# The recurrent stage of a two-block transformer, laid out as a pipeline over heads

**Profile.** One profiled execution on the slowest core, in us unless ns is written; L12 is line 12 of the kernel. 1 busy time (PEld: TensorE's weight loads), 2 busy tenths in 40 slices (PEclk: granted clock), 3 DMA queues, 4 the chain that ended last, 5 costly groups with the idle time before them and its releaser, 6 DMA issues.

```text
span 2550.4 us, 34942 instructions
## 1 busy us (share of the span) xinstructions
PE 2388.2 (94%) x13552; PEld 2035.7 (80%) x13552; DVE 1773.4 (70%) x2025; ACT 1397.6 (55%) x1691; POOL 67.6 (3%) x101
## 2 busy tenths in 40 slices
PE   7999999999999999999989996777999799988999
PEld 6888877888888887888878885556888688855887
DVE  6776787787586678778657755555875677565773
ACT  6555556565465455656546545434654555465652
POOL 2000201000000010000000000000000000000000
PEclk9999999999999999999989998888999899987999
DMA  6655644565555554456545552112655255531553
GB/s 213 192 189 183 181 143 151 165 198 183 190 188 185 191 177 148 142 183 194 184 149 183 195 176 74 61 55 87 198 185 191 87 181 189 176 108 58 191 185 132
DMA packets 344284, 410.53 MB, mean 161 GB/s; under 512 B 7680, under 2 KB 291526, under 8 KB 344048
## 3 DMA queue, kind: packets, MB, share of 16 engines
q1 hardware_dynamic: 339952, 399.30, 47.7%
q0 software_dynamic: 4000, 9.66, 1.6%
q10 hardware_dynamic: 224, 0.07, 0.0%
HBM read 407.80 MB, written 1.20 MB: 160 GB/s over the span
## 4 chain that ended last, share of the span: by engine, by line
PE 72%; DVE 15%; ACT 7%; issue 4%; DMA 1%; SPq 0%; ACTq 0%; DVEq 0%
PE ps L502 44%; PE ps L505 22%; DVE wlo L1491 4%; ACT whi L1011 2%; DVE negm L1578 2%; DVE Lmix L1573 1%; DVE accT L1500 1%; ACT accT L1047 1%; DVE accT L1506 1%; ACT Lmix L1097 1%; PE ps L805 1%; PE ps L804 1%; PE ps L803 1%; DMA raw<-in_w_mem_kv 1%; DVE Lmix L1604 1%
## 5 line engine op out<-in xcount | busy, mean ns | idle before, releaser
L502 PE MATMUL ps<-h,whi 128*128 128x512 f32 x4104 | 1318.4, 402 | 7.0 <-DVE h L1514 6.5
L1491 DVE TENSOR_TENSOR wlo<-raw,whi 128x2048 fp32r<-128x2048 f32 x377 | 863.5, 2292 | 340.5 <-ACT whi L1011 339.4
L505 PEld LDWEIGHTS ps<-h,wlo 128*128 128x128 f32 x4104 | 777.7, 190 | 189.2
L1011 ACT ACTIVATE whi<-raw 128x2048 fp32r<-128x2048 f32 x377 | 721.0, 1914 | 241.5 <-DMA raw<-in_ffn_w_down 166.9
L505 PE MATMUL ps<-h,wlo 128*128 128x256 f32 x4104 | 818.3, 280 | 0.0
L502 PEld LDWEIGHTS ps<-h,whi 128*128 128x128 f32 x4104 | 632.5, 190 | 25.7 <-issue 24.3
L502 PE MATMUL ps<-act,whi 128*128 128x512 f32 x1408 | 441.4, 395 | 0.0
L1047 ACT ACTIVATE accT<-ps 128x512 f32<-128x512 f32 x276 | 163.8, 593 | 439.9 <-PE ps L505 439.4
L1500 DVE TENSOR_TENSOR accT<-ps,accT 128x512 f32<-128x512 f32 x228 | 157.5, 691 | 227.7 <-ACT accT L1047 225.7
L505 PEld LDWEIGHTS ps<-act,wlo 128*128 128x128 f32 x1408 | 264.5, 188 | 62.3
L505 PE MATMUL ps<-act,wlo 128*128 128x256 f32 x1408 | 280.5, 280 | 0.0
(11 more groups left out here) (315 smaller groups left out, 1833.1 us busy)
## 6 DMA issues: line engine op xcount, KB each, us to landing
raw<-in_ffn_w_gate SPq DMA_DIRECT2D x88, 1024.0 KB, 5.2
raw<-in_ffn_w_up SPq DMA_DIRECT2D x88, 1024.0 KB, 5.2
raw<-in_ffn_w_down SPq DMA_DIRECT2D x88, 1024.0 KB, 5.0
raw<-in_w_in SPq DMA_DIRECT2D x30, 1024.0 KB, 5.5
raw<-in_w_gate SPq DMA_DIRECT2D x24, 1024.0 KB, 5.2
raw<-in_w_in_a SPq DMA_DIRECT2D x13, 1024.0 KB, 5.1
raw<-in_w_branch SPq DMA_DIRECT2D x12, 1024.0 KB, 5.0
raw<-in_w_o SPq DMA_DIRECT2D x8, 1024.0 KB, 4.9
```

Of the source, the lines that this page charges most:

```text
L502: mm(dst, whi[:, r, col:col + P], rhs, start=first, stop=False, skip_group_check=True)
L505: return mm(dst[:, 0:SEQ], wlo[:, r, col:col + P], rhs[:, 0:SEQ], start=False, stop=last, skip_group_check=True)
L1011: fn(whi[:, gr % RING, :], raw[:, gr % RING, :], ACT.Copy).then_inc(hi_done, 1)
L1491: v.tensor_tensor(wlo[:, gr % RING, :], raw[:, gr % RING, :], whi[:, gr % RING, :].bitcast(F32), ALU.subtract)\
```

**Starting point.**

| what | value |
|---|---|
| three runs, median (lowest to highest) | 2552.78 us (2549.91 to 2553.7) |
| the profiled execution | 2552.51 us, of which 2550.4 us are the span of the trace |
| busy share of the span: PE, DVE, ACT | 94%, 70%, 55% |
| the recurrent stage, from its first matmul to the first of the output projection | 1518.2 to 1750.9 us |

**Computes.**

```python
proj = h @ w_in_a[l]                     # (256, 1024) @ (1024, 3328)
f = lb[l] + (1.0 - lb[l]) * sigmoid(f_raw)
q = silu(q_raw)
o = hgrn2_recurrence(q, 1.0 - f, i_raw, log(f))      # per head
main = merge_heads(rms_norm_2(o, hgrn_o_gain[l])) * silu(g_raw)
mem_o = memory_attention(qm_raw, ...)    # four small heads, cross attention
x = x + concat([main, mem_o]) @ w_out[l]

# hgrn2_recurrence, for one chunk; c_ is the cumulative sum of log f
decay = exp(where(tri, c_t - c_s, -inf))
scores = einsum('td,sd,tsd->ts', q, k, decay)
o = scores @ v + (q * exp(c_)) @ state
state = exp(c_end) * state + (k * exp(c_end - c_)).T @ v
```

**Patch.** The stage's four engine programs are rewritten around one table of steps, `hgrn_order(s)`, which all engines read. `head_work(z)` gives the heads' steps in an order in which two heads overlap: the turn of a head and its first decay stand between the scores of the head before and its sums. `hD`, `hxk` and `hnat` are doubled by tile or by head parity; `hxq` is gone, since the product with q is written over `hD`.

- Projections use three 256-column matmuls that add into one 256-column place; a slot takes two halves of one bank, and slots alternate between banks 0 and 1. Banks 2 and 3 serve the heads. ACT's copy and DVE's addition fall away; DVE scales straight from the bank. The slot order within a pair becomes f, i, q.
- Scores are made in 64-token blocks: 14 matmuls of 64x64 and one more for the rectangle between the blocks of a tile, plus the 128x128 product between the tiles. DVE masks 448 columns, sums seven pieces with one reduction, and copies two 64x64 pieces.
- The norm goes pair by pair inside the stage (`norm` for pairs 0 and 1), the gating with the slots of g; only pair 2 is left for the end. The output projection begins with the memory tiles (k 6 and 7) and pair 0.

```diff
-    HGRN_STEPS = [3, 4, 5, 6, 7]
-    HEADS_FROM = 4
+    HEADS = 6
+    def head_work(z):
+        j, i = (z - 1) // 6, (z - 1) % 6
+        if z == 0:
+            return [("turn", 0, 0)]
+        if j == HEADS:
+            return [("sums", j - 1, 0), ("norm", HEADS // 2 - 1, 0)] if i == 0 else []
+        w = {0: [("decay", j, 0)], 1: [("sums", j - 1, 0)], 2: [("decay", j, 1)], 3: [("scores", j, 0)],
+             4: [("turn", j + 1, 0)], 5: [("scores", j, 1)]}[i]
...
+        if i == 3 and j in (2, 4):
+            w = w + [("norm", j // 2 - 1, 0)]
+        return w
+    def hgrn_order(s):
...
+        elif s > 5:
+            at_ = {p: [("head", 4 * s - 14 + p)] for p in range(4)}
+        return at_
...
+            def narrow(ks, g, i, rhs):
+                for k in ks:
+                    for nt in range(2):
+                        w = slice(k * SEQ + nt * P, k * SEQ + (nt + 1) * P)
+                        dst = ps[:, 2 * i + nt, 0:SEQ] if i < 2 else ps[:, i % 2, nt * SEQ:(nt + 1) * SEQ]
+                        first = k == 0 and (nt == 0 or i < 2)
+                        mm(dst, whi[:, g % RING, w], rhs[:, k, 0:SEQ], start=first, stop=False, skip_group_check=True)
+                        mm(dst, whi[:, g % RING, w], rhs[:, k, SEQ:], start=False, stop=False, skip_group_check=True)
+                        last = mm(dst, wlo[:, g % RING, w], rhs[:, k, 0:SEQ], start=False, stop=k == KT - 1, skip_group_check=True)
+                return last
...
+                    if arg[0] == 2:
+                        pe.wait_ge(summed, n.e)
+                        for b in (2, 3):
+                            pe.wait_ge(drained[b], n.fill[b])
+                        duo(n.g, n.e, rhs, waits, 6, 6, (6, 7, 0, 1, 2, 3, 4, 5))
...
+                        elif what == "scores":
+                            pe.wait_ge(hx_ready, 2 * hh + t + 1)
+                            fill(6 + t)
+                            for lv in range(7):
+                                for b in (0, HD):
+                                    k_, q_ = hxk[:, t, lv, b:b + HD], hD[:, t, lv, b:b + HD]
+                                    if lv == 6:
+                                        k_, q_ = hk[:, hh, t * P + b:t * P + b + HD], hq[:, hh, t * P + b:t * P + b + HD]
+                                    mm(ps[b:b + HD, 6 + t, lv * HD:(lv + 1) * HD], k_, q_, start=True, stop=True)
...
+                        hooks = {2 * p + 1: (lambda p=p: turn_at(s, p)) for p in range(3)}
+                        narrow_slot(n.g + s, n.e + s, s, h, hooks)
+                        turn_at(s, 3)
```

And on DVE, the part of a head's scores and the loop over slots:

```diff
+                        elif what == "scores":
...
+                            v.tensor_copy(hrect[0:HD, t, :], ps[0:HD, b, 7 * HD:])
+                            v.tensor_tensor(hmul[:, :], ps[:, b, 0:7 * HD], hcst[:, 8 * P:], ALU.mult).then_inc(drained[b], 1)
...
+                            v.tensor_reduce(hdiag[:, t, :], hmul[:, :].rearrange("p (l n) -> p n l", l=7), AX_X, ALU.add)\
+                                .then_inc(hs_half, 1)
+                            dve.wait_ge(hs_half, 2 * hh + t + 1)
+                            last = v.tensor_copy(hrect[HD:, t, :], hdiag[HD:, t, :])
...
                     for s in range(13):
                         split(n.g + s + AHEAD, n.g + s + AHEAD)
+                        for p in range(3):
+                            turn_at(s, p)
+                        if s >= 11:
+                            y_gated(s - 11)
...
+                        dve.wait_ge(slot_done, n.g + s + 1)
...
+                        v.tensor_tensor(dst, src, rstd2, ALU.mult).then_inc(summed, 1)
...
+                        turn_at(s, 3)
```

More of the change, by code:

```diff
@@ L534, in slot, with duo @@
                     statistics()
-            def duo(g, e, rhs, waits, first):
+            def duo(g, e, rhs, waits, first, second=4, order=tuple(range(KT))):
+                ends = (order[0], order[-1])
                 weights(g)
                 acc_bank(e)
-                for k in range(first):
+                for k in order[:first]:
                     waits(k)
-                    part((k,), g, e, rhs)
+                    part((k,), g, e, rhs, ends=ends)
                 weights(g + 1)
                 acc_bank(e + 1)
-                part(range(4), g + 1, e + 1, rhs)
+                part(order[:second], g + 1, e + 1, rhs, ends=ends)
                 if stats_due:
@@ L548, in duo @@
                     statistics()
-                for k in range(first, KT):
+                for k in order[first:]:
                     waits(k)
-                    last = part((k,), g, e, rhs)
+                    last = part((k,), g, e, rhs, ends=ends)
                 last.then_inc(slot_done, 1)
-                part(range(4, KT), g + 1, e + 1, rhs).then_inc(slot_done, 1)
+                part(order[second:], g + 1, e + 1, rhs, ends=ends).then_inc(slot_done, 1)
             def h_in(k):
@@ L1351, in _, with turn_at @@
                     mid, end = unit_steps(MEM_UNITS, Lh, PTh, yh, lambda k: 6 + k)
-                    z = 0
+                    def turn_at(s, p):
+                        for what, z in hgrn_order(s)[p]:
+                            if what == "mid":
+                                mid(z)
+                            elif what == "end":
+                                end(z)
+                            else:
+                                for w in head_work(z):
+                                    head(*w)
@@ new lines, in normed, with turn_at @@
+                    def normed(p):
+                        dve.wait_ge(hn_rs, p + 1)
+                        root = hroot if p == 1 else sq[:, 6:8, :]
+                        pair = sq[:, 2 * p:2 * p + 2, :]
+                        v.scalar_tensor_tensor(pair, pair, gain(1, R_HG), root[:, :, :], ALU.mult, ALU.mult).then_inc(hn_mul, 1)
+                    mid, end = unit_steps(MEM_UNITS, Lh, yh, lambda k: 6 + k)
+                    def turn_at(s, p):
+                        for what, z in hgrn_order(s)[p]:
+                            if what == "mid":
+                                mid(z)
+                            elif what == "end":
+                                end(z)
+                            else:
+                                for w in head_work(z):
+                                    head(*w)
```

431 lines of the change are left out of this document (212 added, 219 removed).

**Outcome.** Faster: a run takes 2.6% less time than it did.

The changed kernel took 2486.48 us (median of four runs, 2485.79 to 2487.99), the kernel before 2553.24 beside it (2549.91 to 2554.15): a ratio of 0.9742, with a 95% interval of 0.9725 to 0.9759. The forecast was 2483. The profiled execution took 2485.95 us with a span of 2484.2, 66.2 less than before, and 65.6 of these lie in the recurrent stage: it ran from 1517.30 to 1684.42, 167.1 us in place of 232.7 (forecast: 164).

The account below looks back on a forecast made before the run. PE was taken to bound the kernel, with waits in the recurrent stage. Its parts, 35 + 46 + 35 + 40 = 156 us, plus 8 of slow clock give 164; 2552.5 - 69.5 = 2483 us, likeliest range 2470 to 2498 (0.62).

Parts of the forecast that it names:

- The step that gave the time: Recurrent stage: steps priced along three engines' lists, plus slow clock, give 164 us in place of 232.7.
- Slots 7 to 9: Middle of the recurrent stage: two heads and three slots take about 35.4 us, where three slots took 62.7.
- The walk: Recurrent stage: row prices put along the lists of PE, ACT and DVE, summing to 156 us at full clock.
- Slow clock: Recurrent stage: about seven waits of 2 us or longer lower PE's clock; 8 us counted, bounds 0 and 25.
- the rival of costly quarter tiles: Scores on PE: small matmuls cost as much as whole ones, 3.3 us a tile; 2506 us, chance 0.06.
- Sums on PE: Sums step of each head on PE: 0.7 us.
- PE's work for the heads: Turn, decays, scores, cross product and sums on PE: 6.7 us a head, 40 for six.
- The rival by which each load drains as well: ACT: drains at table loads add 44 us, ACT sets the stage at about 175; 2495 us, chance 0.02.
- Coupled queues: Recurrent stage: each slot exposes one step of 3 to 4 us, stage 190 us; 2510 us, chance 0.20.
- Everything fitting: Recurrent stage: halves overlap fully and starting waits shrink, stage 137 to 143 us; about 2461 us, chance 0.09.
- The clock: Recurrent stage: waits in every slot keep PE at 1.2 GHz, stage 261 us; 2581 us, chance 0.03.
- the signs of being wrong: Recurrent stage: a middle slot over 15 us, scores' matmuls over 2 us, or DVE's reduction over 1.2.

Follow-up runs that it names:

- the grouped list: Changed kernel with the five matmuls of a head's sums ordered by shape, the two on 64 rows first, then three on 128 rows: 2485.64 us.
- the late split: Changed kernel with DVE's half of the split moved behind the second step of a slot, from slot 3 on: 2478.59 us.
- the best version: Changed kernel with DVE's split behind the second step, sums grouped by shape, masked scores written so the reduction reads side by side: 2477.09 us.

**Why the prediction was right, and where its terms were off.**

The step that gave the time held: the stage was bound by waits and the clock behind them (48.3 of the 65.6 us gained are PE's idle time), and it fell to 167.1 us where 164 were forecast, the output projection then starting at 1684.42 (forecast: near 1682). By its parts:

- *Slots 0 to 3, 4 to 6.* 35 and 46 were forecast, 36.3 and 45.5 measured. The long wait for bank 7 in slot 5 came where it was put (5 us; 4.7 measured).
- *Slots 7 to 9.* 35.4 without slow clock, 39.6 measured. The walk had the right event, PE waiting for scores that stand behind the split (2.7 forecast; 1.88 measured), and 3.1 of the 4.2 us are the slow clock behind it, which the prediction counted apart. Moving the split took the wait away, and the three slots to 34.77: that cause is shown.
- *Slots 10 to 12 and the tail.* 40 forecast, 45.7 measured, slow clock included. The tail's 9.3 us are close to the 8 forecast; the projections that were to lie beside its end start at the lower clock, as they did before, so the output projection kept its 24.8 us where a gain of 1 was counted.
- *Slow clock.* 8 us were counted and about 11 came, inside the bounds of 0 and 25. With the rows of slots 7 to 9 and of the tail above, these are the parts of the stage (slots 0 to 3, 4 to 6, 10 to 12):

```profile
1517.30:1553.61 36.31, 31.50 (x225) 28.24 (x223) 25.14 (x35) 29.03 (x43) 0.00 (x0) 0.95 0.38 119
1553.61:1599.15 45.54, 38.96 (x346) 32.80 (x344) 28.25 (x41) 23.68 (x30) 0.00 (x0) 0.93 0.21 69
1638.75:1675.16 36.41, 34.35 (x315) 29.64 (x313) 24.49 (x28) 24.12 (x29) 0.00 (x0) 0.95 0.26 86
```

PE's busy time times what is missing to a clock of 1.00 is the estimate: 1.6 + 2.7 + 3.4 + 1.7 + 1.4 = 10.8 us. Five waits, of 1.77 to 4.65 us, had the lower level behind them, not the seven counted. "About 2 us" for each holds on the average and not singly: the 1.88 us in slot 8 cost 3.1, a second wait of 1.88 cost 1.6 by the same reading (6.26 us to the end of the decay in place of 4.70), and one of 1.73 (1538.83) nothing. The second one:

```profile
1659.99 0.43 PE L954 MATMUL ps<-hdiag,hnat 64*128 64x64 f32 x2 [1.88 <-DVE hrect L2013]
```

Without the slow clock the stage is at 156 us, the walk's own sum, but by errors that cancel, which is luck: by the same estimate slots 4 to 6 are 3 us shorter than walked, slots 10 to 12 with the tail nearly 3 longer.
- *Scores on PE.* 1.0 us a tile forecast, 1.08 measured (1607.01 to 1608.09), so the rival of costly quarter tiles (3.3) is out.
- *Sums on PE.* This term was mis-sized: 0.7 forecast, 1.56 measured, 5 us over six heads. 0.7 is about what the three matmuls of before take, six records of 0.111; the new step has five matmuls, ten records, and 64 columns in place of 128 take nothing off a record: four of 128x64 in a row take 0.50 in the grouped list, 0.125 each. The changes of the array's rows come on top. The sentence that a price of more than 0.1 us for such a change "shows nowhere" rested on a step that changes only at its ends; this one goes from 64 to 128 rows and back, and its first four matmuls start 0.36 us apart. The Trainium skill, "TensorEngine Tiling (Array Packing)", section "Key Properties", says that a change of the tiling mode drains TensorE. The trace agrees with the direction: grouping takes two changes away and 0.28 us, 0.14 for each.
- *PE's work for the heads.* 6.7 us a head were forecast. In slots 7 to 9 of the late split PE is busy 34.63 us at full clock; less 3 x 5.65 for the projections and 0.6 for a norm's matmul, 17.1 are left, about 8.5 a head. That is 11 us more over six heads, so PE's floor is near 134 us and not 123. Of the 1.8 us a head, the sums are 0.9; most of the rest is that two k tiles beside a step take 1.50 to 1.58 us (1605.43 to 1607.01 in the changed kernel), where 12 x 0.118 = 1.41 were forecast. The walk, with less work on PE and a wait of 2.7 in it, came to a period of 35.4; with the wait gone, PE's own work fills 34.8. That the two numbers are close is luck.
- *Scores on DVE.* A tile was 1.6 us forecast and is 0.61 + 0.93 + 0.21 + 0.19 = 1.94. The term that missed is the reduction, 0.60 if contiguous; 0.93 lies inside the bounds given for its stride. The Trainium skill, "SBUF — State Buffer", section "Door 1: The DMA port swizzle", says that accesses which leave a 16-byte line pay, so that four fp32 are as far as one strides for free. The trace agrees with the direction: the contiguous 0.615 becomes 0.93 for the strided read, and 0.61 becomes 0.99 for the strided write.
- *ACT.* 32 loads of 1.28 us came as counted. The prediction gave them no price in time beyond the walk. Taking half of them away was worth 10.2 us, through DVE, which waits for the exponents and the sigmoid. The rival by which each load drains as well is out, as in the earlier trace rows: behind a load of 1678.89 the silu starts at 1680.19, 0.02 us after the load's end, and the stage is below that rival's 175:

```profile
1678.89 1.28 ACT L1461 ACT_TABLE_LOAD   x1
1680.19 0.63 ACT L1461 ACTIVATE hg<-accT 128x512 f32<-128x512 f32 x1
```

- *The rivals.* Coupled queues at 2510 did not come, but the mechanism shows in slot 8, one of the three in the middle. Everything fitting at 2461 is not reached by the best version either. The clock fell in places and not throughout (0.93 in slots 4 to 12).

Three of the marks set down were missed narrowly: PE's busy time in slots 4 to 12 is 111.04 (100 to 110), slots 7 to 9 take 39.6 (34 to 38), both for the slow clock behind the waits, and a tile's scores on DVE take 1.94 (1.4 to 1.9). One of the signs of being wrong was met: slot 8, a middle slot, takes 17.35 us (1610.82 to 1628.17), over the 15 set down. The walk, which closes a slot ahead of its last step, has 12.3 for it (9.8 to 22.1); counted so, it took 15.2 (1610.46 to 1625.68). Of the difference of 2.9, the slow clock is about 2.2 and PE's work 1.6 (11.2 without wait and slow clock, 1605.30 to 1616.54 in the late split, where 9.6 were walked); the wait was 0.8 shorter.

What the prediction did not price apart is the share of the overlapped order. It carries about 9 of the 66.8 us as built, 15 with the split out of its way. The rest comes from the other parts: shorter scores on PE and DVE, one copy and one addition less a slot, own buffers, and a shorter tail (16.0 to 9.26 us), which no run undid. Undone one at a time, those tried cost from hardly anything to 10 us; undone together with the order, 50.

**What to carry to other kernels.**

Where three engines hand work round a ring, look for the waits behind which PE's clock falls: edits on DVE and on ACT acted here on the same one, and the cheapest was to move one long instruction on DVE behind the short ones that PE waits for. Undoing one part at a time can understate what a change is made of (33 us against 50 here), so undo several together as well. Price small matmuls, matmuls that change shape, the projections beside them, and a reduction that reads with a stride by rows that do the same.

**What the runs showed of the hardware.**

- What a wait costs in clock is not fixed by its length. One of 0.50 us (without the sigmoid) and one of 1.73 left PE's pace as it was; one of 1.88 cost 3.1 us more behind it (granted clock 0.58 from 1622.97 to 1628.17), another of 1.88 (1659.99) 1.6.
- 28 records of 64x64 fp32 matmuls that alternate between two halves of the array take 0.87 us, 0.031 each, against 0.111 for a 128x128 record: less than a third.
- On 128 columns of the array an fp32 record of 64 columns takes no less than one of 128: four of 128x64 take 0.50 us, 0.125 each, against 0.111. Matmuls of two such records that alternate between 64 and 128 rows start 0.36 us apart; each change taken away saved 0.14.
- A stride costs DVE much the same on either side: for 448 elements 0.93 in place of 0.615 us when read, 0.986 in place of 0.609 when written.
